# Modulation of the second layer by row sums on VectorE, and eight first-layer units moved into the level passes

### What does this kernel compute?

```python
def adaln(cvec, w_mod_l, b_mod_l):          # w_mod_l: 1024 x 6144, one per layer
    m = jax.nn.silu(cvec) @ w_mod_l + b_mod_l
    return jnp.split(m[:, None, :], 6, axis=-1)
...
for i in range(DEPTH):                      # DEPTH = 2
    mc = adaln(c_pre, w_mod[i], b_mod[i])
    ms = adaln(c, w_mod[i], b_mod[i])
    hc = modulate(xc, mc[0], mc[1])         # rms_norm(x) * (1 + scale) + shift
    hs = modulate(xs, ms[0], ms[1])
    ...                                     # mixer: layer 0 GLA and GQA, layer 1 Hyena and MLA
    xc = xc + mc[2] * oc                    # gated add, then a SwiGLU FFN with mc[3..5]
```

### What was edited?

The second layer's units leave TensorE: for each, VectorE scales the eight blocks of 256 columns by the conditioning of their rows and adds them up (16 steps of 128x256, two vectors of eight), and TensorE only sums the 128 partitions with four products of one column against ones. The copies, transposes and reductions of the second layer's three groups go; one copy takes their place. In the first layer units 8 to 15 go from the input projection to the level passes, which now hold 16 units with four buffers; two of these lie in `x`, so `x` is written to memory early and read back after the last unit. Some semaphores are merged to make room.

```diff
-MOD_LEVELS = 16
+MOD_LEVELS = 8
...
+        mod_homes = [*modw, *(sb(f"mod_in_x{n}", [P, 2048], at=sb_at["x"] + 8192 * n) for n in range(2)), mod_tail]
+        x_spilled = nc.dram_tensor("x_spilled", [P, KD, T], F32).ap()
...
+        acc = sb("mod_acc", [P, 2, 2, 256], at=sb_at["tmp"])
...
-        MODS_BEFORE = {5: 21, 6: 23}
-        MODS_BEHIND = {0: 16, 1: 17, 2: 18, 3: 19, 4: 20, 5: 22}
+        COL_IN = ({f: f for f in range(8)}, {f: 10 + f for f in range(8)}, {f: 20 + f for f in range(4)})
+        COL_OUT = ({2: 8, 5: 9}, {2: 18, 5: 19}, {})
+        SUM_IN = ({f: f - 2 for f in range(2, 8)}, {f: 8 + f for f in range(2, 8)}, {f: 18 + f for f in range(2, 6)})
+        SUM_OUT = ({0: 6, 1: 7, 4: 8, 7: 9}, {0: 16, 1: 17, 4: 18, 7: 19}, {})
+        COL_STEPS = 2 * KD
+        MODS_BEFORE = {2: (12, 13), 3: (14, 15), 5: (16, 17, 18)}
+        MODS_BEHIND = {0: (8, 9), 1: (10, 11), 5: (19, 20), 6: (21, 22, 23)}
...
                 if n == 1:
                     sp.wait_ge(g_ev, 10)
                     sp.dma_start(spilled, gspec[:, :, :]).then_inc(g_out, 16)
+                    sp.wait_ge(xt_c, KD)
+                    sp.dma_start(x_spilled, x[:, :, :]).then_inc(g_out, 16)
+                if n == 6:
+                    sp.wait_ge(g_out, 32)
+                    sp.wait_ge(unit_done, 1)
+                    for m in range(MOD_LEVELS, MOD_LEVELS + 3):
+                        level_mod_load(m)
...
-            for m in range(MOD_LEVELS + 2, NMOD):
-                sp.wait_ge(m_mm, m - 1)
+            for m in range(MOD_LEVELS + 4, NMOD):
+                sp.wait_ge(m_mm, m - 3)
                 level_mod_load(m)
+            sp.wait_ge(m_mm, NMOD)
+            sp.dma_start(x[:, :, :], x_spilled).then_inc(s_x[0], 16)
...
             for r in range(NPASS):
-                if r in MODS_BEFORE:
-                    level_mod_mm(MODS_BEFORE[r])
+                for m in MODS_BEFORE.get(r, ()):
+                    level_mod_mm(m)
+                if r == 5:
+                    mod_tr(1)
...
-                if r in MODS_BEHIND:
-                    level_mod_mm(MODS_BEHIND[r])
+                for m in MODS_BEHIND.get(r, ()):
+                    level_mod_mm(m)
...
+            def column_sum(m):
+                pe.wait_ge(col_s, COL_STEPS * (m + 1))
+                if m == 0:
+                    pe.wait_ge(rs_ready, 2)
+                for b in range(2):
+                    for v in range(2):
+                        c = 256 + 4 * m + 2 * b + v
+                        ins = pe.matmul(pt[:, c:c + 1], acc[:, m % 2, v, b * P:(b + 1) * P], ones[:, 0:1],
+                                        start=True, stop=True)
+                ins.then_inc(m_mm, 1)
...
                 elif n == QA_U:
-                    act.wait_ge(g_out, 16)
+                    act.wait_ge(g_out, 32)
...
             act.activation(q2[:, :, :], qa[:, :, :], ACT.Copy, scale=2.0).then_inc(q2_ok, 1)
+            level_mod_row(1)
...
+            def column_unit(m):
+                slot, loaded = mod_slot(NMOD + m)
+                dve.wait_ge(m_w[slot], loaded)
+                if m >= 2:
+                    dve.wait_ge(m_mm, NMOD + m - 1)
+                for k in range(KD):
+                    w = modw[slot][:, k * 256:(k + 1) * 256]
+                    for v in range(2):
+                        a, c = acc[:, m % 2, v], sc[:, k, SC_AT + v:SC_AT + v + 1]
+                        if k == 0:
+                            dve.tensor_scalar(a, w, c, None, ALU.mult).then_inc(col_s, 1)
+                        else:
+                            dve.wait_ge(col_s, COL_STEPS * m + 2 * k + v - 1)
+                            dve.scalar_tensor_tensor(a, w, c, a, ALU.mult, ALU.add).then_inc(col_s, 1)
+
+            def columns_copy():
+                dve.wait_ge(m_mm, 2 * NMOD)
+                after(dve.tensor_copy(mod[:, 1].rearrange("p j v -> p (j v)"), pt[:, 256:256 + 4 * NMOD]))
+                dve.sem_inc(m_red, 1)
```

More of the change, by code:

```diff
@@ L390, in build_program @@
         m_first = [sem(f"first_mod_weights_loaded{m}") for m in range(5)] + m_w + [sem("last_first_mod_weights_loaded")]
+        mod_ready = m_w + m_first[0:3]
         m_mm = sem("mod_multiplied")
@@ L394, in build_program @@
         m_red = sem("mod_reduced")
+        col_s = sem("mod_column_steps")
         dve_step = sem("dve_step")
         act_step = sem("act_step")
-        mask_ld = sem("masks_loaded")
         q2_ok = sem("queries_doubled")
-        st_ld = sem("states_loaded")
+        st_ld = sem("states_then_gain_loaded")
         gate_mm = sem("gates_multiplied")
@@ L466, in build_program @@
         g_in = sem("filter_spectrum_reloaded")
-        w_kpe = sem("rotary_key_weights_doubled")
+        w_kpe = sem("masks_then_rotary_key_weights")
         u_shift = sem("projections_shifted")
@@ L500, in build_program @@
         l_rq = sem("mla_queries_rotated")
-        fin_g = sem("gain_loaded")
         fin_t = sem("result_transposed")
@@ L505, in build_program @@
         fin_s = sem("result_column_roots")
-        fin_m = sem("result_mean_squares")
-        fin_r = sem("result_column_rstd")
+        fin_m = sem("result_means_and_rstd")
         fin_d = [sem(f"result_scaled_{e}") for e in ("dve", "act")]
@@ L545, in mods_in @@
             return (m, m + 1) if n >= MOD_AT and m < MOD_LEVELS else ()
-        MODS_BEFORE = {5: 21, 6: 23}
-        MODS_BEHIND = {0: 16, 1: 17, 2: 18, 3: 19, 4: 20, 5: 22}
+        COL_IN = ({f: f for f in range(8)}, {f: 10 + f for f in range(8)}, {f: 20 + f for f in range(4)})
[5 more added lines that the diff above has]
+        MODS_BEHIND = {0: (8, 9), 1: (10, 11), 5: (19, 20), 6: (21, 22, 23)}
+        MOD_HOMES = ([5] + [*range(NMOD, 2 * NMOD, 2)], [6] + [*range(8, NMOD, 4)] + [*range(NMOD + 1, 2 * NMOD, 2)],
+                     [0, *range(9, NMOD, 4)], [1, *range(10, NMOD, 4)], [2, *range(11, NMOD, 4)])
         def mod_slot(n):
-            levels = MOD_LEVELS <= n < NMOD
-            return 1 - n % 2 if levels else n % 2, 16 * ((n - MOD_FIRST) // 2 + 2)
+            s = [n in units for units in MOD_HOMES].index(True)
+            return s, 16 * (MOD_HOMES[s].index(n) + 1)
         def mod_window(n, k):
@@ L609, in _, with mod_load @@
             sp.dma_start(wgate[16:32, 1, :], i_["w_gla_gate_b"][0]).then_inc(s_const, 16)
-            def mod_load(layer, m, s, wait=True):
-                if wait:
-                    sp.wait_ge(m_mm, 24 * layer + m - 1)
+            def mod_load(layer, m, s):
+                if layer == 0:
+                    sp.wait_ge(m_mm, m - 1)
+                elif m < 2:
+                    sp.wait_ge(m_mm, NMOD)
+                else:
+                    sp.wait_ge(col_s, COL_STEPS * (m - 1))
                 src = i_["w_mod"][layer, :, bass.ds(m * 256, 256)].rearrange("(k p) n -> p k n", p=P)
@@ L619, in w_load, with level_mod_load @@
                 sp.dma_start(raw[s][:, 0:kt * n].rearrange("p (k n) -> p k n", k=kt), src).then_inc(w_raw[s], 16)
+            def level_mod_load(m):
+                src = i_["w_mod"][0, :, m * 256:(m + 1) * 256].rearrange("(k p) n -> p k n", p=P)
+                slot = mod_slot(m)[0]
+                sp.dma_start(mod_homes[slot][:, :].rearrange("p (k n) -> p k n", k=KD), src).then_inc(mod_ready[slot], 16)
             for n, (c0, w) in enumerate(EVEN_COLS):
@@ L633, in _ @@
                     sp.dma_start(spilled, gspec[:, :, :]).then_inc(g_out, 16)
[L635 to L640, removed]
+                    sp.wait_ge(xt_c, KD)
[5 more added lines that the diff above has]
+                        level_mod_load(m)
             sp.wait_ge(w_lo, N_EVEN_U)
-            sp.dma_start(masks[:, :, :], i_["c_masks"]).then_inc(mask_ld, 16)
+            sp.dma_start(masks[:, :, :], i_["c_masks"]).then_inc(w_kpe, 16)
             sp.wait_ge(unit_done, N_EVEN_U)
-            level_mod_load(MOD_LEVELS + 1)
+            level_mod_load(MOD_LEVELS + 3)
             for d, name in enumerate(("state_gla_fwd", "state_gla_bwd")):
@@ L691, in out_loads, with ffn_loads @@
                 pairs(sp, KD, body, peel_first=bool(first))
-            def ffn_loads(layer, u0, in_mods={}, out_mods={}):
+            def ffn_loads(layer, u0, in_mods=({}, {}, {}), out_mods=({}, {}, {})):
                 t0 = 0
                 for g, gn in enumerate(GROUPS):
-                    mods = in_mods.get(g, {})
+                    mods = in_mods[g]
                     def body(i, last):
@@ L714, in ffn_loads @@
                     u0 += gn
-                    out_loads(u0, i_["w_ffn_out"][layer, t0 * P:(t0 + gn) * P], gn, mods=out_mods.get(g, {}))
+                    out_loads(u0, i_["w_ffn_out"][layer, t0 * P:(t0 + gn) * P], gn, mods=out_mods[g])
                     u0 += KD
@@ L723, in _ @@
             sp.wait_ge(at_lo, NJ)
[L724 to L729, removed]
+            out_loads(U_OUT0, i_["w_out_even"][0], KD, first=2)
```

(109 more changed lines are left out.)

### What does the profiler show before the change?

The page is one execution under the profiler, slowest core; times in us unless marked ns, Lnnn a source line. Parts: engine busy times, 40 slices in busy tenths (PEclk is TensorE's granted clock), DMA queues, the critical chain, the costliest instruction groups (busy, mean ns, idle before and its releaser), DMA issues.

```text
span 1751.9 us, 27899 instructions
## 1 busy us (share of the span) xinstructions
PE 1693.1 (97%) x11553; PEld 1566.5 (89%) x11553; DVE 833.4 (48%) x1407; ACT 574.3 (33%) x928; POOL 78.3 (4%) x58
## 2 busy tenths in 40 slices
PE   6899995999999999999999999999999999999998
PEld 3589984679999999999999996778999999999998
DVE  4624479564533333333347356844634433433345
ACT  4432463453421112211225443343432212211223
POOL 0000065000000000000000302000000000000000
PEclk8999998999999999999999999999999999999999
DMA  9246223206643334314206203001332132224212
GB/s 313 100 130 215 92 86 105 79 1 193 188 127 119 108 109 144 121 49 119 58 29 197 73 25 99 25 1 40 102 89 60 49 108 72 61 60 113 64 46 79
DMA packets 236562, 168.50 MB, mean 96 GB/s; under 512 B 7669, under 2 KB 232139, under 8 KB 236076
## 3 DMA queue, kind: packets, MB, share of 16 engines
q1 hardware_dynamic: 235540, 166.32, 31.5%
q10 hardware_dynamic: 920, 0.69, 0.2%
HBM read 161.13 MB, written 5.87 MB: 95 GB/s over the span
## 4 chain that ended last, share of the span: by engine, by line
PE 92%; DVE 3%; POOL 1%; ACT 1%; DMA 1%; issue 1%; SPq 1%; ACTq 0%; DVEq 0%
PE ua L993 13%; PE ua L995 13%; PE ua L994 12%; PE ub L993 12%; PE ub L995 12%; PE ub L994 12%; PE pm L909 2%; PE ua L1223 2%; PE ub L1223 1%; PE pm L1250 1%; PE pt L1250 1%; PE ua L1234 1%; DMA mod_first<-in_w_mod 1%; DVE sct L2239 1%; SPq L592 0%
## 5 line engine op out<-in xcount | busy, mean ns | idle before, releaser
L1837 ACT ACTIVATE whi<-raw 128x2048 fp32r<-128x2048 f32 (+2 forms) x101 | 144.3, 1429 | 642.1 <-PE ua L995 322.2
L2097 DVE TENSOR_TENSOR wlo<-raw,whi 128x2048 fp32r<-128x2048 f32 (+2 forms) x118 | 208.6, 1768 | 92.3 <-ACT whi L1609 64.9
L993 PE MATMUL ub<-in_a_high,whi 128*128 128x384 f32 (+1 forms) x720 | 225.5, 313 | 0.4 <-DVE in_a_rest L2515 0.4
L995 PE MATMUL ub<-in_a_high,wlo 128*128 128x384 f32 (+1 forms) x720 | 223.7, 311 | 0.0
L994 PE MATMUL ub<-in_a_rest,whi 128*128 128x384 f32 (+1 forms) x720 | 223.3, 310 | 0.0
L993 PE MATMUL ua<-in_a_high,whi 128*128 128x384 f32 (+1 forms) x704 | 220.0, 312 | 0.0
L995 PE MATMUL ua<-in_a_high,wlo 128*128 128x384 f32 (+1 forms) x704 | 218.8, 311 | 0.0
L994 PE MATMUL ua<-in_a_rest,whi 128*128 128x384 f32 (+1 forms) x704 | 218.3, 310 | 0.0
L993 PE MATMUL ua<-in_b_high,whi 128*128 128x256 f32 (+2 forms) x696 | 217.8, 313 | 0.0
L995 PE MATMUL ua<-in_b_high,wlo 128*128 128x256 f32 (+2 forms) x696 | 216.0, 310 | 0.0
L994 PE MATMUL ua<-in_b_rest,whi 128*128 128x256 f32 (+2 forms) x696 | 215.5, 310 | 0.0
(11 more groups left out here) (609 smaller groups left out, 2722.5 us busy)
## 6 DMA issues: line engine op xcount, KB each, us to landing
raw<-in_w_ffn_in SPq DMA_DIRECT2D x88, 512.0 KB, 5.0
modw<-in_w_mod SPq DMA_DIRECT2D x38, 1024.0 KB, 6.4
raw<-in_w_ffn_out SPq DMA_DIRECT2D x32, 512.0 KB, 3.8
raw<-in_w_in_even SPq DMA_DIRECT2D x10, 1024.0 KB, 7.8
raw<-in_w_in_odd SPq DMA_DIRECT2D x7, 1024.0 KB, 5.6
raw<-in_w_ffn_out SPq DMA_DIRECT2D x16, 384.0 KB, 3.3
mod_first<-in_w_mod SPq DMA_DIRECT2D x5, 1024.0 KB, 12.3
mod_tail<-in_w_mod SPq DMA_DIRECT2D x4, 1024.0 KB, 6.3
```

What stands on the lines that cost most here:

```text
L993: pe.matmul(dst, wh, xh, start=first, stop=False)
L995: return pe.matmul(dst, wl, xh, start=False, stop=last)
L1837: act.activation(whi[s][:, 0:width] if dst is None else dst, raw[s][:, 0:width], ACT.Copy).then_inc(w_hi, 1)
L2097: dve.tensor_tensor(lo, src[s][:, 0:width], hi.bitcast(F32), ALU.subtract).then_inc(w_lo, 1)
```

### What were the times without the change?

| what | value |
|---|---|
| median of three runs | 1749.45 us |
| profiled execution, its own time | 1754.43 us |
| span of its trace | 1751.9 us |
| PE busy, share of the span | 1693.1 us, 97% |
| DVE busy, share of the span | 833.4 us, 48% |
| ACT busy, share of the span | 574.3 us, 33% |
| 140 to 185 us (input projection) | PE 45.00 of 45, DVE 19.30, clock 1.00 |
| 262 to 305 us (level passes) | PE 24.70 of 43, DVE 38.92, clock 0.82 |
| 500 to 640 us (first layer's FFN) | PE 140.00 of 140, DVE 50.41, clock 1.00 |
| loads of the modulation matrix, 38 of 1024 KB | 6.4 us from issue to landing, median |

### Did it help?

The kernel needs nearly the same time, 0.39% less.

| kernel | median, us | lowest to highest | runs | time against before, 95% interval |
|---|---|---|---|---|
| before | 1749.43 | 1747.95 to 1752.55 | 6 | |
| after | 1744.23 | 1740.09 to 1744.69 | 6 | 0.9961 (0.995 to 0.9971) |

What follows compares the result with a forecast made beforehand. TensorE was taken to set the pace where the change acts, except in the level passes, where VectorE is busier. Sum: 1749.45 - 14.7 (second layer) - 8.6 (input projection) + 5 (level passes) = 1731 us, range 1721 to 1743.

Steps and rivals of the forecast that it cites:

- Price of the column products: On TensorE, in place of the second layer's units: 96 one-column products at 0.112 us each, at most 10.8 us added.
- What is removed in the second layer: On TensorE: the second layer's 24 units go, 25.5 us of matmuls, about 1.06 us each; net about -14.7 us.
- The input projection: The first layer's eight units leave the input projection on TensorE, which saves 8.6 us.
- x's copy to memory "should hide": The copy of x to memory and back should hide under the projection and the attention; no time was charged.
- 5 us of the level passes' 9 on the path: Eight units between the level passes add about 9 us of TensorE work; idle time takes some, 5 us lengthen the kernel.
- VectorE keeps up: In the FFN's input units: 16 VectorE steps of 0.4 us, 6.5 us a unit, fit with 2 to 3 us left.
- The way to the slow side: VectorE's 16 steps take 10 us, about 2 us behind in each of 20 FFN units; near 1765 us; slower 0.07.

### Why was the prediction wrong?

The time was forecast at 1731 us (1721 to 1743), and 1744.2 us were measured: the direction was right, the size 3.5 times too large by the medians and about twice at equal granted clock. The main cause is the price of the column products that replace the second layer's units: each is two passes of TensorE, 0.109 us each, not one. With 96 passes fewer, by accumulating the sums in fp32r, the kernel took 1730.73 us, and the first layer's FFN alone fell by 10.4 us, from 491.08 to 480.65. That it lands on the forecast's time is chance: the units removed were priced 3.3 us too low, the first layer's part fell 3.6 us short, and the two cancel. This other half of the change, the first layer's eight units, was to bring 8.6 - 5 = 3.6 us and brought nothing: a store and the loads took its gain back. The rest of the shortfall, about 4 us, lies in the granted clock: at equal clock the change gains 9 to 10 us (1740.1 to 1740.2 us against 1748.8 to 1750.0, and 1744.1 to 1744.7 against 1753.3 to 1754.8), but after's median is at the lower clock and before's at the higher. Whether the change itself brings the lower clock more often (four runs of six, before four of eleven) is not shown.

- **Price of the column products: the step that failed.** It read 0.112 us for a product from a row of eleven matmuls in the attention and called 10.8 us an upper bound for 96. That row counted passes: the loop's six products of 128 columns leave twelve records in the trace. Two passes at 0.109 us come to 96 x 2 x 0.109 = 20.9 us, 10 us more than the bound.
- **What is removed in the second layer.** 25.5 us were taken from busy time. An FFN unit follows the last one after 15.37 us with a modulation unit between them and after 14.17 us with nothing between them, so a modulation unit costs 1.20 us and 24 cost 28.8. Too small by 3.3 us, which hid a part of the error above. Net this half gave 8.4 us where 14.7 were forecast; alone it takes the kernel to 1740.74 us from 1749.86.
- **The input projection.** 8.6 us were forecast; with the store of x out of the way it is 10.9 us (173.67 to 162.81). Busy time was the base again; at 1.20 us a unit the eight come to 9.6 us, and what the other 1.3 are was not separated.
- **x's copy to memory "should hide": failed.** Issued ahead of the third unit's weights, it made their load 18.4 us long and that unit 4.0 us late, and TensorE came out of that wait at half clock for 3.4 us, which cost 1.5 us more. With the store put behind a later load, the unit is on time again and the clock stays at 1.00.
- **5 us of the level passes' 9 on the path: too few, and for another reason.** The passes grew by 8.2 us, from 50.3 to 58.5. The forecast charged TensorE's own work; with all 16 units but a quarter of each load (the rest of these rows is left out) they take 50.6 us, so that work costs nothing. What costs is 13 loads of 1 MB (three come earlier) in a stretch that took 50 us before: at 240 to 254 us the DMA engines move 304 GB/s and are 0.94 busy, and TensorE waits 8.5 us for loads. At about the same clock in the passes (0.91 and 0.90) whole loads cost 5.1 us over quarter loads, 55.6 against 50.6; the other 2.9 us came with a clock of 0.81 and longer waits, which were not separated.
- **VectorE keeps up: right.** Forecast 6.5 us a unit and 2 to 3 us left in an FFN unit; measured 6.15 us and 3.6 us of idle time. The step itself is longer than the 0.4 us estimated, 0.477 us, but steps overlap: 336 of them keep VectorE busy for 135.0 us, 0.40 us each. The way to the slow side, VectorE holding up TensorE, did not come: with fewer passes on TensorE and the same steps on VectorE the FFN got faster.

With the measured sizes the sum is -8.4 - 10.9 + 4.0 + 1.5 + 8.2 = -5.6 us. It is near the -5.2 of the medians, but each size is from one or two executions: over these stretches the two traces differ by 7.1 us, as before's has a stretch of half clock of its own in the projection, and with the 55.6 us that the passes also took the sum would be -8.5.

So the eight first-layer units bring nothing at all: 10.9 us won in the projection, 5.5 + 8.2 us paid back (5.5 + 5.3 where the passes' clock was higher), and the whole change is no faster than its second-layer half: 1740.1 and 1740.2 us against 1740.6 at a clock of 0.991.

### What carries over to other kernels?

Before pricing an instruction from a row, divide the row's count by the count that the source issues: a full-width fp32 matmul left two records here, and its price was its passes, even with one moving column. When work moves from a bound stage to one with idle time, check its loads against the new stage's length and not only its engine time: 13 MB through four buffers in 50 us came too late here, while the matmuls were free. A store that "hides" still has a place in the queue; put it behind the loads that are needed next.

### What was not expected of the hardware?

A pass with one moving column costs as much as a pass with 128: 0.10 to 0.109 us against 0.112 us, which would fit the 128-column weight load setting the price; no run varied the load. The same kernel's launches come in two groups 4 us apart, 1740.2 and 1744.4 us, with mean granted clocks of 0.991 and 0.984 to 0.986, and so do before's, 1749.4 and 1753.9 us.
